# A fused transformer stack: the units of differential attention taken one step further ahead, and squares summed before the wait for the next product

## The edit

In the attention, TensorE's scores and VectorE's maximum for unit t+1 are issued in iteration t, ahead of the work on unit t-1; the first ones stand before the loop. In VectorE's iteration the joined map of unit t-1 comes first and then the maximum of unit t+1, where it was that of unit t. ScalarE's program is unchanged. In the residual sums, the squares of group g-1 are added before the wait for group g's product and before its adds, where they came behind them. `first`, the sums of the next weight tile, also stands before that wait, and in the `seven` form the last sums of a group stand before the squares.

```diff
--- before.py
+++ after.py
@@ -658,8 +658,6 @@
     dve, sem = s.eng, s.sem
 
     def add(pair, g):
-        if first:
-            first(g)
         if seven:
             run, tile = RUN_AT[name, g, 0]
             for j in range(SHAPE_OF[name][1] - 1):
@@ -679,16 +677,17 @@
                 ins.then_inc(sem["dve_emptied"], s.one("dve_emptied"))
             else:
                 ins.then_inc(sem["x_ready"], s.one("x_ready"))
+        if seven:
+            sums_dve(s, m, run, tile + SHAPE_OF[name][1] + 1)
+
+    for g in range(SHAPE_OF[name][0]):
         if squares and g:
             squares_sum_dve(s, m, (2 * g - 2, 2 * g - 1), squares)
-        if seven:
-            sums_dve(s, m, run, tile + SHAPE_OF[name][1] + 1)
-
-    if seven:
-        for g in range(SHAPE_OF[name][0]):
-            add(None, g)
-    else:
-        product_empty(s, m, name, add)
+        if first:
+            first(g)
+        if not seven:
+            wait_product(s, name, g)
+        add(m.pairs[:, GROUP_AT[name, g] % 2], g)
     dve.wait_ge(sem["dve_emptied"], EMPTIED_BEFORE[name] + SHAPE_OF[name][0])
     if squares:
         squares_sum_dve(s, m, (DK - 2, DK - 1), squares)
@@ -1143,22 +1142,27 @@
     pe.wait_ge(sem["bonus_out"], s.next("bonus_out"))
     pe.wait_ge(sem["rotated"], s.next("rotated"))
     n = len(units)
-    for t in range(n + 2):
-        if t < n:
-            tt, h, keys = units[t]
-            if t >= 2:
-                pe.wait_ge(sem["exps"], t - 1)
-            q0 = tt * P
+
+    def scores(t):
+        tt, h, keys = units[t]
+        if t >= 2:
+            pe.wait_ge(sem["exps"], t - 1)
+        q0 = tt * P
+        for part in range(2):
+            rows = slice(64 * part, 64 * part + 64)
+            ins = pe.matmul(m.bank[:, 2 * (t % 2) + part, 0:CTX], m.p0[rows, 14 + h, q0:q0 + P],
+                            m.p0[rows, 18 + h, 0:CTX], start=True, stop=True)
+        if keys > CTX:
             for part in range(2):
                 rows = slice(64 * part, 64 * part + 64)
-                ins = pe.matmul(m.bank[:, 2 * (t % 2) + part, 0:CTX], m.p0[rows, 14 + h, q0:q0 + P],
-                                m.p0[rows, 18 + h, 0:CTX], start=True, stop=True)
-            if keys > CTX:
-                for part in range(2):
-                    rows = slice(64 * part, 64 * part + 64)
-                    ins = pe.matmul(m.bank[:, 2 * (t % 2) + part, CTX:TOK], m.q_rot[rows, h, q0 - CTX:q0 - CTX + P],
-                                    m.p0[rows, 18 + h, CTX:TOK], start=True, stop=True)
-            ins.then_inc(sem["scores"], s.one("scores"))
+                ins = pe.matmul(m.bank[:, 2 * (t % 2) + part, CTX:TOK], m.q_rot[rows, h, q0 - CTX:q0 - CTX + P],
+                                m.p0[rows, 18 + h, CTX:TOK], start=True, stop=True)
+        ins.then_inc(sem["scores"], s.one("scores"))
+
+    scores(0)
+    for t in range(n + 2):
+        if t + 1 < n:
+            scores(t + 1)
         v = t - 1
         if 0 <= v < n:
             keys = units[v][2]
@@ -1234,6 +1238,16 @@
 def diff_dve(s, m, units):
     dve, sem = s.eng, s.sem
     n = len(units)
+
+    def top(t):
+        keys = units[t][2]
+        dve.wait_ge(sem["scores"], t + 1)
+        if t >= 2:
+            dve.wait_ge(sem["exps"], t - 1)
+        dve.tensor_reduce(m.row_max[:, 2 * (t % 2):2 * (t % 2) + 2], m.bank[:, 2 * (t % 2):2 * (t % 2) + 2, 0:keys],
+                          AX.X, ALU.max, negate=True).then_inc(sem["row_max"], s.one("row_max"))
+
+    top(0)
     for t in range(n + 1):
         v = t - 1
         if 0 <= v < n:
@@ -1252,13 +1266,8 @@
             p = m.diff_probs[:, v % 2]
             dve.scalar_tensor_tensor(p[:, 0, 0:keys], p[:, 1, 0:keys], share, p[:, 0, 0:keys], ALU.mult, ALU.add) \
                 .then_inc(sem["parts_joined"], s.one("parts_joined"))
-        if t < n:
-            keys = units[t][2]
-            dve.wait_ge(sem["scores"], t + 1)
-            if t >= 2:
-                dve.wait_ge(sem["exps"], t - 1)
-            dve.tensor_reduce(m.row_max[:, 2 * (t % 2):2 * (t % 2) + 2], m.bank[:, 2 * (t % 2):2 * (t % 2) + 2, 0:keys],
-                              AX.X, ALU.max, negate=True).then_inc(sem["row_max"], s.one("row_max"))
+        if t + 1 < n:
+            top(t + 1)
     dve.wait_ge(sem["root"], s.next("root"))
     dve.reciprocal(m.dstat[:, 1], m.dstat[:, 1]).then_inc(sem["dve_step"], s.one("dve_step"))
     dve.wait_ge(sem["dve_step"], s.made("dve_step"))
```

## The program it belongs to

```python
# differential attention, per head: two score maps from the two halves of q and k
a1 = softmax(q1 @ k1.T)            # 64-wide halves
a2 = softmax(q2 @ k2.T)
o  = (a1 - lam * a2) @ v
o  = rms_norm(o) * subln_g * (1 - 0.2)

# after a product with an output weight
x = x + gate * (y @ w)             # w: 1024 output columns
h = rms_norm(x) * gain             # needs the sum of x*x over all 1024 features
```

## Where the time went without the edit

| | |
|---|---|
| median of 3 runs | 2354.39 us |
| the profiled execution, its own time | 2355.68 us |
| its span in the trace | 2353.7 us |
| granted TensorE clock, mean | 0.973 of full speed |
| TensorE busy | 2202.5 us (94%) |
| VectorE busy | 1175.0 us (50%) |
| ScalarE busy | 512.7 us (22%) |
| row maxima of the attention, first and last start | 248.5 and 296.8 us |
| ends of the residual products | 647, 1091, 1526, 1742, 2131 us |

### Its profile

The page is one execution under the profiler, slowest core; times in us unless marked ns, Lnnn a source line. Parts: engine busy times, 40 slices in busy tenths (PEclk is TensorE's granted clock), DMA queues, the critical chain, the costliest instruction groups (busy, mean ns, idle before and its releaser), DMA issues.

```text
span 2353.7 us, 39762 instructions
## 1 busy us (share of the span) xinstructions
PE 2202.5 (94%) x17482; PEld 1745.2 (74%) x17482; DVE 1175.0 (50%) x2218; ACT 512.7 (22%) x1086; POOL 157.3 (7%) x180
## 2 busy tenths in 40 slices
PE   6999778997989999998999999999989999998998
PEld 3444478885478888785556666799978877788998
DVE  2264543445165555574556455278443353227884
ACT  2233532221010000002344344000002133302200
POOL 0003011221000000000212112000000000000000
PEclk9999999998989999998999999999989799999999
DMA  7221012221112235541222122335435422243543
GB/s 295 72 72 72 19 38 75 75 75 38 67 58 90 90 111 214 215 179 72 72 72 84 59 72 72 143 131 183 162 122 201 143 90 90 72 142 127 174 169 124
DMA packets 38100, 260.65 MB, mean 111 GB/s; under 512 B 4631, under 2 KB 6183, under 8 KB 7336
## 3 DMA queue, kind: packets, MB, share of 16 engines
q1 hardware_dynamic: 34416, 248.83, 29.1%
q10 hardware_dynamic: 2616, 6.11, 0.7%
q0 software_dynamic: 896, 3.18, 0.4%
HBM read 256.49 MB, written 1.08 MB: 109 GB/s over the span
## 4 chain that ended last, share of the span: by engine, by line
PE 50%; DVE 1%; ACT 0%; issue 0%; DVEq 0%; ACTq 0%
PE pairs L302 14%; PE pairs L1588 10%; PE pairs L180 10%; PE pairs L2528 4%; PE bank L302 3%; PE pairs L1717 1%; PE pairs L2482 1%; PE bank L1626 1%; PE bank L1691 1%; PE bank L2462 1%; PE bank L1681 1%; PE bank L1656 1%; PE bank L1665 0%; PE bank L2438 0%; PE bank L1683 0%
## 5 line engine op out<-in xcount | busy, mean ns | idle before, releaser
L180 PE MATMUL pairs<-h_sb,ring_sb 128*128 128x512 f32 (+1 forms) x1008 | 346.8, 506 | 9.9 <-DVE h_sb L1555 5.9
L180 PEld LDWEIGHTS pairs<-h_sb,ring_sb 128*128 128x128 f32 x1008 | 195.6, 195 | 159.7 <-issue 137.1
L1588 PE MATMUL pairs<-h_sb,ring_sb 128*128 128x512 f32 (+1 forms) x784 | 265.2, 494 | 2.5 <-ACT h_sb L553 2.5
L1588 PEld LDWEIGHTS pairs<-h_sb,ring_sb 128*128 128x128 f32 x784 | 147.7, 191 | 109.2 <-issue 98.8
L302 PE MATMUL pairs<-mid 128*128 128x128 f32 (+1 forms) x1232 | 182.1, 303 | 0.1
L302 PEld LDWEIGHTS pairs<-mid 128*128 128x128 f32 x1232 | 166.7, 193 | 8.6 <-issue 0.4
L322 DVE TENSOR_TENSOR mid<-ring_sb 128x512 f32<-128x512 f32 (+1 forms) x98 | 66.8, 682 | 165.1 <-DMA ring_sb<-weights 82.3
L180 PE MATMUL pairs<-big,ring_sb 128*128 128x256 f32 (+1 forms) x576 | 121.4, 376 | 3.4 <-DVE one L2654 2.8
L180 PEld LDWEIGHTS pairs<-big,ring_sb 128*128 128x128 f32 x576 | 109.0, 214 | 15.9 <-DVE one L2654 3.2
L302 PE MATMUL pairs<-h_sb,ring_sb 128*128 128x128 f32 (+1 forms) x736 | 108.7, 303 | 4.7 <-ACT h_sb L553 4.0
L1874 DVE SCALAR_TENSOR_TENSOR big<-pairs,vec_table,big 128x508 f32<-128x508 f32 (+3 forms) x128 | 76.8, 672 | 62.1 <-ACT big L1775 62.1
(11 more groups left out here) (466 smaller groups left out, 3464.7 us busy)
## 6 DMA issues: line engine op xcount, KB each, us to landing
ring_sb<-weights SPq DMA_DIRECT2D x237, 1024.0 KB, 4.8
x_sb<-tokens ACTq DMA_DIRECT2D x1, 2048.0 KB, 12.1
mid<-bias_table POOLq DMA_DIRECT2D x1, 1536.0 KB, 7.2
const_table<-consts ACTq DMA_DIRECT2D x1, 1410.0 KB, 7.1
mid<-bias_table POOLq DMA_DIRECT2D x1, 1024.0 KB, 11.6
out<-x_sb ACTq DMA_DIRECT2D x4, 256.0 KB, 2.6
lora_w<-lora ACTq DMA_DIRECT2D x1, 512.0 KB, 15.5
vec_table<-vectors SPq DMA_DIRECT2D x1, 285.0 KB, 22.0
```

The lines of the kernel that those rows point to most:

```text
L180: last = pe.matmul(out, w[:, k, c, :], rhs(j * kt + k), start=(j == 0 and k == 0), stop=(j * kt + k == k_end - 1))
L1588: ins = pe.matmul(m.pairs[:, at % 2, c, 0:T], w[:, k, c, :], m.h[:, k, TOK - T:TOK], start=(k == 0), stop=(k == 7))
```

## A guess before measuring

It took waits to bound the kernel: ScalarE for maxima behind joins, TensorE at residual ends for VectorE's sums. Attention 15, weight sums 7.6 and squares 6.1 made 28.7 us off 2354.4: 2325.7, predicted as 2326 us, range 2319 to 2334.

## Measured

The kernel now needs 1.5% less time.

| | before | after |
|---|---|---|
| median | 2354.38 us (4 runs, 2353.92 to 2359.32) | 2319.59 us (4 runs, 2316.63 to 2325.82) |
| ratio | | 0.9846, 95% interval 0.9828 to 0.9864 |
| span of the profiled execution | 2353.7 us | 2316.5 us |
| granted TensorE clock, mean | 0.973 | 0.977 |

What follows compares the result with a forecast made beforehand.

Steps and rivals of the forecast that it cites:

- Attention, 15 us forecast: Attention loop: maximum one unit earlier cuts 512-key units from 3.85 to 2.65 us (9.6 us), plus 5.4 us in 256-key units.
- the about 7 us of waiting in the 256-key units: Attention: the rest of ScalarE's 17.7 us idle beyond the 512-key units' 9.6 us; 5.4 us of it counted as gain.
- Weight sums, 7.6 us forecast: Ends of three products: four weight sums fill idle time before the wait, saving 2.54 us at each, 7.6 us in all.
- Squares, 6.1 us forecast: Five product ends: two of four squares move ahead, saving 1.55 us at hy_out and mlp0_down, about 1.0 at the others.
- The sum: Whole kernel: 15 + 7.6 + 6.1 = 28.7 us off 2354.4, with nothing else counted.
- The range: Whole kernel: predicted time between 2319 and 2334 us, around 2326.
- The way to the other side: Attention, mlp0_down, mlp1_down: scores before due transposes and squares' earlier waits give back all, 2362 us; chance of slower 0.01.

## Afterwards

### Why the prediction was right in its reasons and short in its size

**The main cause.** Two serial chains held work that had no need to be in them. In the attention, VectorE's maximum stood behind the join of the unit before, and ScalarE waited 17.7 us for maxima; after the change it waits 0.2 us, and the stretch fell from 57.7 to 40.5 us. At the ends of the five residual products, VectorE did weight sums and older squares after the product had come, while TensorE stood idle; those ends (each from the last matmul of the product to the first matmul of the norm) fell by 13.2 us together. Made alone, the attention's half measured 2337.7 us and the residual half 2337.9, against 2355.3 before; both together 2319.6 against 2354.4.

**Attention, 15 us forecast, 17.2 measured: the step that failed.** The mechanism was right and the size too small. The prediction put a 512-key unit at 2.65 us for fear that TensorE's ordered queue would come late; it took 2.55 us, ScalarE's own work, which had been read as 2.54. Of the about 7 us of waiting in the 256-key units it counted only 5.4, and all but a trace of the 17.7 us came back. The gain depends on the pair of profiles compared: with the old order on both engines the attention took 57.7 to 60.3 us in four profiles, with the new order 40.5 us at a granted clock of 1.00 and 42.3 at 0.92. On average that is 18 us.

**Both queues.** The prediction treated the maximum and the scores as one move. With VectorE's maximum ahead and TensorE's scores where they were, the kernel took 2385.6 us, 30 us slower: the scores stood behind the transposes and the value product, and these behind a join that the maximum now preceded. With only the scores ahead it took 2355.4 us. So the scores' lead has no gain of its own and is yet the condition for the 17 us.

**Weight sums, 7.6 us forecast, 7.6 measured.** With only these moved the kernel took 2346.2 us against 2355.9, and the ends of hy_out, ssd_out and out2 fell by 7.6 us. **Squares, 6.1 us forecast, 5.6 measured.** With two of the four sums of squares moved ahead as well, the ends fell by a further 1.5 us each at hy_out and mlp0_down, where the rows are 512 wide, and by 0.8 to 1.0 at the other three.

**What was left out: the granted clock.** The sum put the stretches behind the ends at no change. In the kernel before, TensorE idled 5.3 us at the end of out2 and its next matmuls ran at half clock, 0.50, the level of 1.2 GHz (352 ns each); after the change it idled 2.0 us and they ran at 1.00, the 2.4 GHz level (250 ns). The last feed-forward behind it took 219.3 to 219.4 us in the four profiled kernels with short idle time at out2, and 220.2 in the four with the old one. Behind ssd_out the second MLP took 208.7 to 210.0 us instead of 210.8 to 211.2. In the whole change these two gave 0.8 and 1.3 us, about 2 us which the forecast lacked. A run with the old order and TensorE kept busy by added matmuls in its waits had the same short stretches, so the clock is their cause. Behind hy_out nothing of this kind shows: the first MLP took 435.7 to 438.5 us in the three kernels whose first matmuls took 250 ns, and 435.9 to 438.2 in the five with 352. The Trainium skill says of the clock, in "TensorE: Matmul & The Clock Gate", Part 1, that the array runs at 1.2 GHz when it has been idle and returns to 2.4 GHz after sustained work; these traces agree: behind out2 the granted clock of the kernel before was 0.50 for 2.5 us and 0.89 in the next 17.5.

**The range.** It ended at 2319 us; the ratio puts the kernel at 0.9846 x 2354.38 = 2318.1 us, 0.9 us below, and the median of four runs at 2319.6. Between the two profiles 37.2 us are gone, 8.5 more than the forecast 28.7: 2.2 in the attention, about 2 behind ssd_out and out2, and almost 5 in stretches that the forecast left alone, while the squares gave 0.5 less. So the largest part of the miss is not in any term of the sum. It is also the least certain part: by the medians 34.8 us are gone, and the miss is 6.1.

**The way to the other side** was that scores would hold up transposes that are due, and that the earlier squares would starve TensorE in the two seven-product layers. Neither cost anything that could be seen. ScalarE, which copies the transposes out, waited 1.6 us for them in the whole attention, where it had waited 0.9. The first MLP took 436.2 us against 435.9 and the second 209.6 against 210.9.

**What stays open.** Almost 5 of the 37.2 us stand in stretches with no experiment of their own (before the attention 1.2, scan 1.9, first MLP -0.3, state space layer 2.0). In two of them TensorE's busy time fell by as much as the stretch, for the same number of matmuls: before the attention from 225.2 to 224.2 us, in the state space layer from 420.9 to 418.9. The rows of the state space layer, before and after (stretch, length, then busy times and counts of PE, PEld, DVE, ACT and POOL, then the granted clock, DMA share and GB/s):

```profile
1094.50:1523.60 429.10, 420.92 (x1852) 281.47 (x1852) 215.42 (x331) 163.28 (x221) 69.50 (x57) 0.98 0.22 79
```

```profile
1069.00:1496.14 427.14, 418.94 (x1852) 280.86 (x1852) 218.90 (x337) 163.27 (x221) 69.46 (x57) 0.99 0.22 79
```

That points to the granted clock; whether the change caused it is not shown. It need not have: with the residual half alone, the same order in this layer, it took 428.8 us. Over the eight profiles the scan stretch ran from 335.7 to 339.7 us and the second block's attention from 379.5 to 382.6. No run separated a small effect from that scatter.

### What to carry to other kernels

Where engines wait for each other in a circle, ask for each instruction what stands in front of it in its own queue, not only what it needs; then move it ahead on every queue that feeds it, since the consumer ahead of its producer made this kernel 30 us slower. Work that doesn't need the awaited tile belongs in front of the wait as long as the idle time there covers it (here 8 us were still left). Where a move shortens TensorE's idle time, ask what the clock gives back: here 0.8 us behind the end of out2 and 1.3 us behind that of ssd_out, both cut from over 5 us to 2, and nothing that could be seen behind hy_out, cut from 7.3 to 3.3 us.

### What the runs showed of the hardware that had not been expected

TensorE's clock followed its idle time closely enough to be seen at single ends. But a full clock at the first matmuls did not always last: behind hy_out it was 0.90 for 2.5 us after the change and 0.72 in the next 17.5, where before it had been 0.50 and then 0.76, and the 20 us had 0.74 and 0.73. The one-column matmuls of the norm took 250 ns after idle times of 2.0 to 3.3 us and 352 ns after idle times of 4.7 us and more, without an exception at the ends of the five products in eight profiles. In the attention the same 236 matmuls kept TensorE busy for 32.0 us at a granted 1.00, 34.5 at 0.94, 38.9 at 0.86 and 53.6 at 0.61, so the same work took longer in the loop that made TensorE wait most. How much of the 30 us lost with the maximum ahead alone is due to this was not measured. How the rest of a run's clock is granted varied between runs of one kernel: the four runs after the change had mean clocks from 0.971 to 0.977 and times from 2316.6 to 2325.8 us, the lowest clock with the longest time, but the shortest time with 0.975.
